# Half of a gathered weighted sum on VectorE instead of a quarter, in a two-block float32 kernel

**Profiler page.** One profiled execution on the slowest core, in us unless ns is written; L12 is line 12 of the kernel. 1 busy time (PEld: TensorE's weight loads), 2 busy tenths in 40 slices (PEclk: granted clock), 3 DMA queues, 4 the chain that ended last, 5 costly groups with the idle time before them and its releaser, 6 DMA issues.

```text
span 1494.5 us, 17592 instructions
## 1 busy us (share of the span) xinstructions
PE 1223.4 (82%) x6525; PEld 885.1 (59%) x6525; DVE 1043.1 (70%) x1921; ACT 426.2 (29%) x740; POOL 563.8 (38%) x626
## 2 busy tenths in 40 slices
PE   6997897677886555566766578999999999999997
PEld 3555575244443222222222238999989999899996
DVE  5777467888688775866666646677777768575655
ACT  1155313121112110211111114333345546243342
POOL 4100026777777777777777742010010000000000
PEclk9998899789988888877777799999999999999999
DMA  9926049999999999999999986788757555356651
GB/s 326 356 73 225 18 170 356 395 409 392 409 409 410 409 409 399 410 409 409 409 410 410 409 336 229 263 287 287 272 190 249 176 177 184 113 170 226 202 189 71
DMA packets 179709, 435.45 MB, mean 291 GB/s; under 512 B 13882, under 2 KB 84611, under 8 KB 179639
## 3 DMA queue, kind: packets, MB, share of 16 engines
q0 software_dynamic: 84384, 306.26, 52.2%
q1 hardware_dynamic: 94214, 126.18, 25.3%
q10 hardware_dynamic: 1040, 2.10, 0.4%
HBM read 433.44 MB, written 2.14 MB: 291 GB/s over the span
## 4 chain that ended last, share of the span: by engine, by line
PE 47%; POOL 27%; issue 10%; DVE 8%; DMA 5%; ACT 2%; SPq 0%; DVEq 0%; POOLq 0%
POOL arena L776 21%; PE quad L1472 13%; PE quad_a L1577 7%; POOL ring L776 6%; PE quad_a L1486 6%; PE quad_a L1176 4%; DMA ring<-in_ffn_w_gu_dram 2%; PE quad_a L1274 2%; PE quad L1256 2%; PE quad_a L1654 2%; PE quad_a L1426 2%; PE quad_a L1642 2%; DVE ring L2076 1%; DMA arena<-in_peer_v_dram,arena 1%; PE quad_a L1500 1%
## 5 line engine op out<-in xcount | busy, mean ns | idle before, releaser
L1426 PE MATMUL quad_a<-arena 128*128 128x512 f32 x384 | 204.6, 697 | 120.8 <-DMA arena<-in_peer_v_dram,arena 120.8
L1426 PEld LDWEIGHTS quad_a<-arena 128*128 128x128 f32 x384 | 85.4, 227 | 239.3 <-issue 239.1
L776 POOL DMA_INDIRECT arena<-in_peer_v_dram,arena x193 | 189.6, 982 | 60.9 <-issue 58.0
L1472 PE MATMUL quad<-u_hi,w_hi 128*128 128x256 f32 x704 | 199.1, 283 | 2.0 <-DVE u_lo L1978 2.0
L1472 PE MATMUL quad<-u_lo,w_hi 128*128 128x256 f32 x704 | 199.0, 283 | 0.0
L1472 PE MATMUL quad<-u_hi,w_lo 128*128 128x256 f32 x704 | 198.8, 282 | 0.0
L1936 DVE TENSOR_TENSOR w_lo<-ring,w_hi 128x2048 fp32r<-128x2048 f32 x66 | 150.7, 2289 | 53.0 <-ACT w_hi L966 52.9
L776 POOL DMA_INDIRECT arena<-in_peer_u_dram,arena x168 | 165.1, 983 | 58.1 <-issue 50.6
L719 POOL DMA_DIRECT2D arena<-in_w_ada_dram x60 | 31.8, 531 | 397.3 <-DVE arena L1720 395.1
L960 ACT ACTIVATE arena<-ident,arena 128x128 f32<-128x128 f32 x192 | 59.6, 389 | 340.9 <-DVE arena L2083 340.9
L2093 DVE SCALAR_TENSOR_TENSOR hx<-arena,hx 128x1024 f32<-128x1024 f32 x46 | 59.1, 1284 | 137.5 <-DMA arena<-in_peer_v_dram,arena 137.2
(11 more groups left out here) (368 smaller groups left out, 2399.6 us busy)
## 6 DMA issues: line engine op xcount, KB each, us to landing
ring<-in_ffn_w_gu_dram SPq DMA_DIRECT2D x44, 1024.0 KB, 8.8
arena<-in_w_ada_dram POOLq DMA_DIRECT2D x60, 512.0 KB, 6.3
ring<-in_ffn_w_down_dram SPq DMA_DIRECT2D x22, 1024.0 KB, 5.0
ring<-in_w_mix_in_dram SPq DMA_DIRECT2D x20, 1024.0 KB, 6.1
arena<-in_peer_w_query_dram SPq DMA_DIRECT2D x4, 2048.0 KB, 8.0
ring<-in_w_ada_dram POOLq DMA_DIRECT2D x12, 512.0 KB, 10.3
arena<-in_w_in_dram SPq DMA_DIRECT2D x3, 2048.0 KB, 34.7
arena<-in_w_out_dram SPq DMA_DIRECT2D x2, 2048.0 KB, 11.2
```

The costliest lines, as they stand in the source:

```text
L776: gp.indirect_dma_start(out=rows_of(n), out_offset=None, in_=t["peer_" + kind][0], in_offset=bass.IndirectOffsetOnAxis(ap=expert[tt][:, sl ...
L1426: last = te.matmul(sum_side[tt][:, cols], diag[:, i % DIAGS], rows_of(n)[:, cols], start=(slot == pe_slots[0]), stop=(slot == pe_slots[-1] ...
L1472: last = te.matmul(psum[c][:, w * SEQ:(w + 1) * SEQ], weight[a][:, k, (c % 2) * P:(c % 2 + 1) * P], (u_hi, u_lo)[b][:, k], start=(k == 0 a ...
```

**Timings so far.**

| what | before |
|---|---|
| median of 3 runs | 1496.66 us |
| the profiled execution's own time | 1496.19 us |
| its span in the profile | 1494.5 us |
| mean granted TensorE clock | 0.901 |
| TensorE busy over the span | 1223.4 us (82%) |
| VectorE busy over the span | 1043.1 us (70%) |
| GpSimd busy over the span | 563.8 us (38%) |
| first indirect DMA issued | 229.5 us |
| last indirect DMA issued | 878.16 us |

**Reference program.**

```python
def _peer(h, w_query, sub_keys, u, v):
    def chunk(xc):
        q = (xc @ w_query).reshape(PEER_CHUNK, PEER_HEADS, 2, PEER_SUBKEY_DIM)
        s = jnp.einsum('chpd,hpnd->chpn', q, sub_keys).astype(jnp.float32)
        s1, i1 = lax.top_k(s[:, :, 0], PEER_TOPK)
        s2, i2 = lax.top_k(s[:, :, 1], PEER_TOPK)
        ...
        experts = e1 * PEER_N_KEYS + e2
        g = jax.nn.softmax(best, axis=-1)
        u_sel = jnp.take(u, experts, axis=0)
        act = jax.nn.gelu(jnp.einsum('cd,chkd->chk', xc, u_sel), approximate=False)
        v_sel = jnp.take(v, experts, axis=0)
        return jnp.einsum('chk,chkd->cd', (g * act).astype(v.dtype), v_sel)
```

**Change tried.** The slots that TensorE sums are now the even ones; the odd ones are VectorE's. Of a group's 8 V sets VectorE adds 4 and TensorE sums 4. Over both tiles VectorE goes from 64 to 128 adds, and TensorE and ScalarE from 192 sets and diagonals to 128. The last slot of a tile is VectorE's and the last but one TensorE's, in both versions.

```diff
         def on_pe(tt, slot):
 
-            return slot % 4 != 3
+            return slot % 2 == 0
```

**After the run.** Run time went up by 0.66%.

The changed kernel takes 1507.99 us (median of 5 runs, 1503.27 to 1512.81) where the kernel before takes 1496.66 us. The ratio is 1.0066, with a 95% interval of 1.0050 to 1.0082. The profiled execution took 1503.27 us, the shortest of the five, over a span of 1501.5 us. The traced execution of the kernel before took 1496.19 us, so the two traces show 7.1 us of the 11.3 between the medians. The kernel before was run again beside the experiments, with medians of 1498.41 us (14 runs) and 1497.60 us (9 runs), so one or two of the 11.3 us belong to the first runs of that kernel. A ratio is worked out over the runs of both kernels, with its interval, and need not be the quotient of two medians.

A forecast was written before the change was run, and what follows sets the result against it. The prediction took the gathers, with DMA engines full at 409 GB/s, to bound the stage. From 1496.7 us it took 2.6 off at the end and added 8 of starved DMA: 1502 us, between 1492 and 1520.

The forecast's parts named there:

- The gathers bound the stage, so TensorE's relief saves nothing there: Mid-stage gathers: DMA engines full at 409 GB/s, 20.5 us a group, so TensorE's 64 sets fewer save nothing.
- GpSimd meets an unreleased buffer two sets, 2.6 us, sooner: V buffers behind VectorE's routing: the first of a group is now slot 1, not 3, so GpSimd stops 2.6 us sooner.
- 8 us of starved DMA, 2 us at each of some four routing turns: Gathers, where VectorE also routes (340 to 360, 400 to 500 us): some four turns lose 2 us each, 8 us together.
- The hold of an issue under an add costs less than GpSimd's lead: Mid-stage gather issues starting under an add end 0.8 us after it; this costs some 0.1 us, less than GpSimd's lead.
- 2.6 us less at the end, because TensorE keeps up: End of the gathers: with 4 sets a group TensorE keeps up, so the end is the last add, 2.6 us less.
- The time, 1502 us: Whole kernel: 1502 us, between 1492 and 1520; chances 0.53 within 0.5%, 0.40 slower and 0.07 faster by over that.

**Why the direction was right and the sum too small.**

The prediction was 1502 us, 5.4 us slower than before, as 8 us lost in the gathers less 2.6 gained at their end. The gathers are 512 indirect DMAs of 512 KB each (a set), which GpSimd issues into a ring of buffers; a V set's buffer comes free when TensorE or VectorE has summed it, and 8 V sets, slots 0 to 7, make a group.

The main cause of the measured 0.7% is where VectorE's first add of a group stands, early in the gather stage. GpSimd refills the ring in order. TensorE frees a V buffer as soon as its set has landed and been multiplied; VectorE frees one only when, in program order, it is through with routing work. With the odd slots on VectorE, the first buffer so held is that of slot 1 and no longer slot 3, so GpSimd stops two issues earlier: one gather waited 4.95 us where one waited 2.47. The DMA had little queued then (the late gather landed 5.2 us after its issue, where late in the stage 9.2 us are usual) and ran at 345 GB/s in place of 364 from 229 to 280 us. In all the gathers lose 6.2 us, 681.2 against 675.0, in two steps: some 4 us around 255 us and 2.9 us around 363 us, of which half a microsecond comes back later. With the first eight V groups by the old split the loss is gone (ratio 0.9995); with only those by the new split nearly all of it is there (1.0060). With two adds in each of these groups as before, but at slots 1 and 5, 4.8 of the 6.2 us are lost without any added work (ratio 1.0045); with four adds at slots 3, 5, 6 and 7 it is 1.8 us (1.0027). Whether this smaller part comes from VectorE's added work or from the gather issues that the adds hold up is open.

The size of the ring is part of this, though no run varied it. The ring has 11 buffers up to the 128th set, issued up to 389 us, and 15 and then 19 only behind that, so a late release early on holds up a set only 11 places behind. Both places of loss, and nearly all of the eight groups that these runs changed, lie in the part with 11 buffers. The loss is shown for those groups; that it is the small ring and not the routing work of that time that makes them costly is not shown.

Point by point:

- **The gathers bound the stage, so TensorE's relief saves nothing there.** Right. TensorE's busy time fell by 99 us, and the gathers took 6.2 us longer; from 400 to 500 us the DMA moved 409 GB/s in both kernels.
- **GpSimd meets an unreleased buffer two sets, 2.6 us, sooner.** Right in mechanism, and in size at the first place: GpSimd stops two sets earlier in the ring and waits 4.95 us where it waited 2.47. At the place around 363 us it is 2.57 against 1.33.
- **8 us of starved DMA, 2 us at each of some four routing turns.** The total was near (6.2 us), the four turns of 2 us were not: there were two places, with some 4 and 2.9 us. The one around 363 us is the end of the routing turn that the prediction had named from 340 to 360 us; the larger one, around 255 us, it had not named. From 400 to 500 us, which it also named since VectorE would be busy 97 us of 100, VectorE was busy 92.9 us and the DMA moved 409 GB/s as before. So the busy share of VectorE did not tell where the loss would be. The prediction also counted on 19 buffers throughout, where the early part has 11 and the stretch from 400 to 500 us had 15 to 19.
- **The hold of an issue under an add costs less than GpSimd's lead.** Right for the later part of the gathers, and shown: with the first eight V groups by the old split the issues were still 7.2 us longer in all than before the change, nearly all of it behind those groups, and the time was the same (ratio 0.9995). There the hold only shortens GpSimd's lead: in the changed kernel, from 650 to 860 us, an issue landed 9.2 us later in the median, where it was 15.5 before. For the early part the runs bound it: with two adds at slots 1 and 5 the issues were no longer than before and 4.8 us were lost all the same, while with four late adds, with the longest issues of all, 1.8 us were lost. The size per issue was put too low, 0.1 us from one example; the 102 issues of the changed kernel held by more than 0.06 us under an add lost 0.23 us each. The Trainium skill, in SBUF — State Buffer, section "Who interferes with whom", says that a VectorE instruction with two SBUF inputs contends with a GpSimd instruction that reads SBUF, and one with at most one SBUF input does not, outside VectorE's 2-port modes. By that rule the gather issues, which read their indices from SBUF, are held by an add from `hx` and not by one from PSUM, and the traces agree: 1.93 us for an issue under two adds of the first kind in a row, 0.93 us for one that started under an add from PSUM.
- **2.6 us less at the end, because TensorE keeps up.** This step failed. The final add did follow the last landing 2.5 us closer, but the first matmul with the second block's feed-forward weights came 10.2 us behind that landing, as against 10.5: a gain of 0.3 us. The prediction stopped its sum at the add. Of the 2.2 us given back, 1.3 us are one small VectorE instruction, a 128x128 TENSOR_SCALAR, that took 1.56 us and not 0.29. It started at 902.14, just behind a DMA issue of GpSimd at 902.13, and ended at 903.70, 0.09 us behind the end of the MEMSET that GpSimd ran after this issue; before, it had started 0.15 us ahead of such an issue. The other 0.9 us are the 16 matmuls behind it, which took 3.68 us and not 2.05: the granted clock was 0.54 while they ran, near the lower level of 1.2 GHz, and 1.00 before. The three other kernels with the new split at the end show the same two things (1.56 to 1.57 us, clock 0.50) and the same 10.2 us. Why the clock was low is open: TensorE had been waiting for each set in these four kernels, where it came out of a long run of matmuls in the kernel before, but with the old split at the end it was 1.00 in one further trace and 0.50 in another. Those two old-split traces had 10.7 and 12.4 us there, so the gain of 0.3 us rests on single traces too.
- **The time, 1502 us.** The median was 1507.99 us, inside the range of 1492 to 1520. The likeliest outcome by the prediction, within 0.5% with a chance of 0.53, did not come; slower by over 0.5% had 0.40. The two terms of the sum were each off by some 2 us and the errors cancelled: +8 and -2.6 make +5.4, and the traces have +6.2 and -0.3, which make +5.9. That they came so near is luck. The rest lies outside the sum: of the traces' 7.1 us, -2.5 lie ahead of the first landing, where nothing was changed, and 3.6 in the second block, where ScalarE waited 71.5 us for the weights of the feed-forward layers and not 68.0. All five other kernels also show 593 to 597 us for that block, the one with a ratio of 0.9995 as well, against 590.1 in the single trace of before; so I do not put it down to the change, nor to the wait, which was 68.0 us in one of these five as well (593.0 us). The 4.2 us between the traces' 7.1 and the medians' 11.3 lie in executions without a trace. One or two of them are the kernel before, whose later medians were 1498.41 and 1497.60 us; the others stay open.

**What to carry to other kernels.**

When work is moved between two engines that free the same ring of buffers, count first how many buffers the ring has at each stage of the kernel (here 11 early and 19 late), and ask which buffer of a group is freed last in ring order and what stands ahead of that release in program order; a release two sets earlier in the ring can cost more than the added work (4.8 us against 1.8 here). Look for the cost where the issuer has little lead, not where the busy share is highest: here all of it arose before 389 us, where a set landed 6 to 7 us behind its issue in the median, and none where it was 7.7 us and more. And carry a gain at a join on to the first instruction of the next stage that the critical path needs: here 2.5 us at the add were 0.3 us at the next stage's first matmul with weights.

**What the runs showed of the hardware.**

The issue of an indirect gather by GpSimd takes 0.94 us; when it starts under a VectorE instruction with two SBUF inputs, it ends about 0.82 us after that instruction does. In the changed kernel 105 of the 114 issues longer than 1 us fit this. Behind a first held issue the next ones start late under the next add, and each of two or three in a row takes 1.08 us. With more such adds each costs less: in the kernel before 48 issues held by an add lost 14.9 us between them (0.31 us each), in the changed kernel 102 issues lost 23.9 us (0.23 us each).

The hold works in the other direction as well. The 128x128 TENSOR_SCALAR that started 0.01 us behind a DMA issue of GpSimd took 1.56 us and not 0.29, in the changed kernel and in the three others with the new split at the end (1.57, 1.56 and 1.56 us). The issue itself took 0.53 us; the instruction ended 0.08 to 0.09 us behind the MEMSET of 0.97 us that GpSimd ran next, in all four. The Trainium skill, in the same section of SBUF — State Buffer, says of VectorE's 2-port modes that whoever issues first keeps the shared pair of ports and the other fully blocks; the two starts, 0.01 us behind here and 0.15 us ahead before, agree with it. The MEMSET started 0.51 us behind the TENSOR_SCALAR and was still not held by it, so the order of starts does not explain the whole 1.56 us.
